# Projection stages write the next product's operand unscaled; the root of the norm multiplies the results

**Trace summary.** The page is one execution under the profiler, slowest core; times in us unless marked ns, Lnnn a source line. Parts: engine busy times, 40 slices in busy tenths (PEclk is TensorE's granted clock), DMA queues, the critical chain, the costliest instruction groups (busy, mean ns, idle before and its releaser), DMA issues.

```text
span 2451.8 us, 37299 instructions
## 1 busy us (share of the span) xinstructions
PE 2331.3 (95%) x14226; PEld 2063.5 (84%) x14226; DVE 1586.6 (65%) x2327; ACT 1271.1 (52%) x1383; POOL 226.6 (9%) x53
## 2 busy tenths in 40 slices
PE   6999988999999999989899988977999999999999
PEld 6999977888888887878788767867888888888888
DVE  6777766777777776666566665655556555655566
ACT  6556554666666665454566575354333333433343
POOL 4777720000000000000000000000000000000000
PEclk9999999999999999999999989989999999999999
DMA  5444444444444443536344422532555555555556
GB/s 221 172 172 173 172 162 173 172 163 171 156 156 167 156 161 128 191 137 236 142 154 147 144 86 86 188 120 69 187 188 188 188 190 188 188 189 188 189 190 223
DMA packets 57408, 409.16 MB, mean 167 GB/s; under 512 B 6496, under 2 KB 6624, under 8 KB 8544
## 3 DMA queue, kind: packets, MB, share of 16 engines
q1 hardware_dynamic: 57312, 407.82, 46.7%
HBM read 405.70 MB, written 2.10 MB: 166 GB/s over the span
## 4 chain that ended last, share of the span: by engine, by line
PE 87%; ACT 4%; DVE 4%; issue 3%; DMA 1%; SPq 0%; DVEq 0%; ACTq 0%
PE G L347 23%; PE G L346 23%; PE G L345 11%; PE G L348 11%; PE G L354 4%; PE G L355 4%; PE G L356 4%; DMA RAW<-stream_dram 1%; ACT HI L323 1%; PE A L976 1%; PE A L964 1%; PE A L1003 1%; DVE LO L330 0%; DVE HN L454 0%; PE A L978 0%
## 5 line engine op out<-in xcount | busy, mean ns | idle before, releaser
L323 ACT ACTIVATE HI<-RAW 128x2048 fp32r<-128x2048 f32 x381 | 728.1, 1913 | 838.3 <-DMA RAW<-stream_dram 835.1
L330 DVE TENSOR_TENSOR LO<-RAW,HI 128x2048 fp32r<-128x2048 f32 x332 | 760.2, 2290 | 327.4 <-ACT HI L323 325.9
L347 PE MATMUL G<-HX,HI 128*128 128x512 f32 x2056 | 834.0, 406 | 41.4 <-DVE HX L473 21.4
L346 PE MATMUL G<-HX,HI 128*128 128x512 f32 x2056 | 819.2, 398 | 0.0
L345 PE MATMUL G<-HX,LO 128*128 128x256 f32 x2056 | 576.6, 280 | 0.0
L348 PE MATMUL G<-HX,LO 128*128 128x256 f32 x2056 | 575.1, 280 | 0.0
L345 PEld LDWEIGHTS G<-HX,LO 128*128 128x128 f32 x2056 | 390.4, 190 | 95.3
L348 PEld LDWEIGHTS G<-HX,LO 128*128 128x128 f32 x2056 | 391.8, 191 | 86.4
L347 PEld LDWEIGHTS G<-HX,HI 128*128 128x128 f32 x2056 | 395.2, 192 | 48.9 <-DVE HX L473 22.9
L346 PEld LDWEIGHTS G<-HX,HI 128*128 128x128 f32 x2056 | 389.6, 189 | 0.0
L337 POOL TENSOR_TENSOR LO<-RAW,HI 128x2048 fp32r<-128x2048 f32 x49 | 226.3, 4619 | 99.8 <-ACT HI L323 99.3
(11 more groups left out here) (346 smaller groups left out, 2534.5 us busy)
## 6 DMA issues: line engine op xcount, KB each, us to landing
RAW<-stream_dram SPq DMA_DIRECT2D x381, 1024.0 KB, 4.8
X<-x_dram SPq DMA_DIRECT2D x4, 512.0 KB, 5.2
MB<-mem_dram SPq DMA_DIRECT2D x4, 512.0 KB, 5.6
out_dram<-X SPq DMA_DIRECT2D x4, 512.0 KB, 7.7
CON<-constants_dram SPq DMA_DIRECT2D x1, 981.0 KB, 16.4
VEC<-vectors_dram SPq DMA_DIRECT2D x1, 623.5 KB, 17.4
VEC<-vectors_dram SPq DMA_DIRECT2D x1, 272.0 KB, 6.9
CON<-constants_dram SPq DMA_DIRECT2D x1, 64.5 KB, 1.9
```

Source lines behind the costliest of these rows:

```text
L323: nc.scalar.activation(HI[:, c.slot(RING), :], RAW[:, c.slot(RING), :], ACT.Copy).then_inc(hi_ready, 1)
L330: nc.vector.tensor_tensor(LO[:, c.slot(RING), :], RAW[:, c.slot(RING), :], HI[:, c.slot(RING), :].bitcast(F32), ALU.subtract).then_inc(lo_ ...
L346: return nc.tensor.matmul(res, wh, both[:, k, :, :], start=False, stop=last)
L347: nc.tensor.matmul(res, wh, both[:, k, :, :], start=first, stop=False)
```

**Starting point.**

| | before |
|---|---|
| median of 3 runs | 2457.18 us |
| the profiled execution | 2453.64 us |
| its span in the profile | 2451.8 us |
| TensorE busy | 2331.3 us, 95% |
| VectorE busy | 1586.6 us, 65% |
| ScalarE busy | 1271.1 us, 52% |
| mean granted clock of TensorE | 0.979 |
| chain that ended last | PE 87%, ACT 4%, DVE 4%, issue 3%, DMA 1% |

**Computes.**

```python
def rms_norm(x, g):
    y = x * lax.rsqrt(jnp.mean(x * x, axis=-1, keepdims=True) + EPS)
    return y * g

x = x + conformer_conv(rms_norm(x, conv_norm), ...)       # ends in (..) @ w_out
x = x + hgrn2_mixer(rms_norm(x, hgrn_norm), ...)          # h @ w_in, 16 heads, (..) @ w_out
h = rms_norm(x, g_mix)                                    # h @ w_in, two attentions
x = x + concatenate([o_nsa, o_gla]) @ w_out
hq, hm = rms_norm(x, g_cross), rms_norm(mem, g_mem)       # hq @ w_cq, hm @ w_ck, hm @ w_cv
x = x + cross_attention(hq, hm) @ w_co
hf = rms_norm(x, g_ffn)
gg, uu = split(hf @ w_gu, 2)
x = x + (silu(gg) * uu) @ w_down
```

**Change tried.** A projection stage that feeds a norm now also writes the next operand, one tile at a time, as its results are added to X: ScalarE copies gain times X, without the root, to the high part in the buffer that the stage doesn't read (HX or HXB), and VectorE writes the low part. The root goes to a new tile RS, and each result of the following products is multiplied by it after eviction (`evict_scaled`), in 217 places: 80 in hgrn, 13 and 32 in the two mix stages, 4 in cross, 88 in the FFN. The first two chunks of a stage follow a plan (`gemm_ahead`) in which the matmuls for the sums stand between products. hgrn's heads write the output projection's operand into HXB, each two heads later, and the last head's small matmuls stand among the first products of that projection. Besides, the last two gates of the conv stage stand earlier on ScalarE, and the loads of mem wait for hgrn's output projection to end.

```diff
+        def gemm_ahead(pe, c, r, h, plan, operand):
+            for part in plan:
+                if not isinstance(part, tuple):
+                    part(pe)
+                    continue
+                m, k0, k1 = part
+                if k0 == 0:
+                    wait(pe, lo_ready, c + m + 1)
+                    wait(pe, g_free[(r + m).slot(NG)], (r + m).turn(NG))
+                pe.wait_ge(h_ready, h + k1)
+                for k in range(k0, k1):
+                    mm = product(halves(r + m), c + m, k, operand, k, k == 0, k == KT - 1)
+                if k1 == KT:
+                    mm.then_inc(mm_done, 1)
+        def evict_scaled(dve, c, r, out):
+            evict(dve, c, r, out)
+            taken(dve, r)
+            nc.vector.tensor_tensor(out, out, RS[:], ALU.mult).then_inc(scaled, 1)
...
+            def plan(self, cut=KT - 1):
+                return [(0, 0, cut), self.sums, (1, 0, cut), (0, cut, KT), (1, cut, KT)]
...
         class Project:
...
-                def square(r, ft):
+                def feed(r, ft):
                     taken(act, r)
                     wait(act, n_ss, ft + self.n.sq(-1))
                     nc.scalar.activation(SQ[:, ft.slot(2), :], tile(X, ft), ACT.Square).then_inc(n_sq, 1)
+                    nc.scalar.activation(tile(self.feeds[:, :, 0, :], ft), tile(X, ft), ACT.Copy,
+                                         scale=vec(self.n.gain, ft)).then_inc(n_hx, 1)
...
             def dve(self, dve):
+                def low(ft):
+                    wait(dve, n_hx, ft + (self.hx + 1))
+                    nc.vector.scalar_tensor_tensor(tile(self.feeds[:, :, 1, :], ft), tile(X, ft), vec(self.n.gain, ft),
+                                                   tile(self.feeds[:, :, 0, :], ft).bitcast(F32), ALU.mult, ALU.subtract).then_inc(h_ready, 1)
...
-            kv(last)
-            output(last)
-            sums(last)
+            hgrn_out.plan = [(0, 0, 4), lambda pe: kv(last), (0, 4, 14), (1, 0, 4), lambda pe: output(last), (1, 4, 6),
+                             lambda pe: sums(last), (1, 6, 14), (0, 14, 15), (1, 14, 15), (0, 15, 16), (1, 15, 16)]
...
+            parts[0].plan = [(0, 0, 12), lambda pe: sums_x(3), (1, 0, 12), (0, 12, 16), (1, 12, 16)]
...
             def result(h, m, out):
-                evict(dve, head_chunk(h, m), head_result(h, m), out)
+                evict_scaled(dve, head_chunk(h, m), head_result(h, m), out)
...
             activate(0)
             for g in range(len(TWOS)):
+                if g == 1:
+                    gate(KT - 2)
+                if g == 3:
+                    gate(KT - 1)
...
-                if g == 3:
-                    gate(KT - 2)
...
-                if g == 5:
-                    gate(KT - 1)
...
-            norm_hg.root(act)
-            norm_hg.high(act)
...
-            norm_hg.scale(dve)
```

More of the change, by code:

```diff
@@ L77 @@
 START = [(0, 2), (2, 4), (4, 8), (8, 12), (12, 16)]
-FILLS = [START, TWOS, EVEN, EVEN, EVEN, EVEN, EVEN, EVEN, EVEN[:1], EVEN]
+ONES_ = [(k, k + 1) for k in range(16)]
+FILLS = [START, TWOS, ONES_, ONES_, ONES_, EVEN, EVEN, ONES_, EVEN[:1], ONES_]
 H_CONV, H_CONVY, H_HG, H_HGY, H_MIX, H_MEM, H_MIXY, H_CROSS, H_CO, H_FF = [
@@ L403, in evict, with was_scaled @@
                                     ALU.add).then_inc(g_free[r.slot(NG)], 1)
+        def evict_scaled(dve, c, r, out):
+            evict(dve, c, r, out)
+            taken(dve, r)
+            nc.vector.tensor_tensor(out, out, RS[:], ALU.mult).then_inc(scaled, 1)
+        def was_scaled(eng, n):
+            wait(eng, scaled, n + 1)
         def taken(eng, r):
@@ L431, in hn, with root @@
             def hn(self, k):
-                return k + KT // GRP * self.n + (len(START) - KT // GRP if self.n else 0)
+                return k + (len(START) if self.n else 0)
             def roots(self):
                 return self.n - (self.n > 3)
-            def root(self, act):
+            def root(self, act, out=None):
                 act.wait_ge(n_ss, self.sq(KT))
@@ L441, in root, with rooted, sums @@
                 act.wait_ge(n_ln, self.roots() + 1)
-                nc.scalar.activation(RR[:], LR[:], ACT.Exp, scale=-0.5).then_inc(n_rr, 1)
-            def scale(self, dve, between=None):
+                nc.scalar.activation((RR if out is None else out)[:], LR[:], ACT.Exp, scale=-0.5).then_inc(n_rr, 1)
+            def rooted(self, dve):
                 dve.wait_ge(n_rr, self.roots() + 1)
[L447 to L468, removed]
+            def sums(self, pe):
+                mean = A[self.bank][:, 0:T]
+                pe.wait_ge(n_ss, self.sq(KT - 1))
+                nc.tensor.matmul(mean, ONES, LR[:], start=True, stop=False)
+                pe.wait_ge(n_sq, self.sq(KT))
+                nc.tensor.matmul(mean, ONES, SQ[:, (KT - 1) % 2, :], start=False, stop=True).then_inc(n_ss, 1)
+            def plan(self, cut=KT - 1):
+                return [(0, 0, cut), self.sums, (1, 0, cut), (0, cut, KT), (1, cut, KT)]
         def lo_part(dve, hh, src, g, before=0):
@@ L579, in tiles @@
                         if first and j < 2 and self.fill is not None:
-                            if j == 0:
+                            if j == 0 and self.plan is None:
                                 gemm_two(pe, At(self.c0), At(self.r0), self.fill, operand=self.operand)
+                            elif j == 0:
+                                gemm_ahead(pe, At(self.c0), At(self.r0), self.fill, self.plan, self.operand)
                         else:
@@ L607, in tiles @@
                             self.aside[1](act)
-                        if not (last and j + self.ahead > 5):
+                        if not (last and j + self.ahead > 5) and not (first and j < self.done):
                             split_hi(act, At(self.c0 + j + self.ahead, 4, i))
                         if self.n and not (first and j == 0):
-                            square(At(self.r0 + j - 1, 4, i), At(j - 1, 4, i))
+                            feed(At(self.r0 + j - 1, 4, i), At(j - 1, 4, i))
                 apart = int(self.ends or self.ahead > 2)
@@ L626, in tiles @@
                         c, r, ft = At(self.c0 + j, 4, i), At(self.r0 + j, 4, i), At(j, 4, i)
-                        if self.ahead == 2:
+                        if self.ahead == 2 and not (first and j < self.done):
                             split_lo(dve, c + 2)
+                        if self.n and not (first and j == 0):
+                            wait(dve, n_sq, ft + self.n.sq(0))
+                            wait(dve, n_ss, ft + self.n.sq(-1))
+                            nc.vector.tensor_tensor(LR[:], LR[:], SQ[:, (ft - 1).slot(2), :], ALU.add).then_inc(n_ss, 1)
+                            low(ft - 1)
                         wait(dve, mm_done, c + 1)
@@ L632, in tiles @@
                         nc.vector.tensor_tensor(tile(X, ft), tile(X, ft), G[:, r.slot(NG), T:2 * T], ALU.add).then_inc(g_free[r.slot(NG)], 1)
-                        if self.n and not (first and j == 0):
-                            wait(dve, n_sq, ft + self.n.sq(0))
-                            wait(dve, n_ss, ft + self.n.sq(-1))
-                            nc.vector.tensor_tensor(LR[:], LR[:], SQ[:, (ft - 1).slot(2), :], ALU.add).then_inc(n_ss, 1)
                         if self.ahead > 2 and not (last and j + self.ahead > 5):
@@ L657, in build @@
         norm_hg = Norm("hgrn_norm", H_HG, C_HG - 1, 5)
-        conv_out = Project(C_CONVO, R_CONVO, norm_hg, H_CONVY, operand=HXB, ahead=3)
+        conv_out = Project(C_CONVO, R_CONVO, norm_hg, H_CONVY, operand=HXB, ahead=3, feeds=HX)
         SUMS = 3
@@ L1054, in root, with high, head @@
                 nc.scalar.activation(RR[:], LR[:], ACT.Exp, scale=-0.5).then_inc(hg_rr, 1)
-            def head(h, p):
-                c, r = head_chunk(h, 0), head_result(h, 0)
+            def high(p):
+                wait(act, hg_y, p + 1)
+                nc.scalar.activation(tile(HBH, p), YS[:, p.slot(2), :], ACT.Copy).then_inc(hg_hh, 1)
+            def head(h, p, pp):
+                c = head_chunk(h, 0)
                 split_hi(act, c + 2)
+                if not p:
+                    norm_hg.root(act, RS)
                 if p:
@@ L1093, in hgrn_act @@
             for j in range(4):
-                head(At(j), At(j - 1) if j else None)
+                head(At(j), At(j - 1) if j else None, At(j - 2) if j > 1 else None)
             with act.Fori(1, 4) as i:
                 for j in range(4):
-                    head(At(j, 4, i), At(j - 1, 4, i))
+                    head(At(j, 4, i), At(j - 1, 4, i), At(j - 2, 4, i))
             last = At(HEADS - 1)
[L1099 to L1102, removed]
             gate(last)
             keys(last)
-            high(0)
-            high(1)
+            high(last - 1)
+            split_hi(act, At(C_HGO + 2))
+            act.preload_act_table_set("natural_log")
             square(last)
             root(last)
-            high(2)
```

(75 more changed lines are left out.)

137 lines of the change are left out of this document (74 added, 63 removed).

**Effect.** The kernel now needs 1.2% less time.

| | before | after |
|---|---|---|
| median | 2457.47 us (4 runs) | 2428.19 us (4 runs, 2423.46 to 2434.97) |
| ratio to before | | 0.9884, 95% interval 0.987 to 0.9897 |
| the profiled execution | 2453.64 us | 2434.97 us |
| its span in the profile | 2451.8 us | 2433.2 us |
| VectorE busy | 1586.6 us | 1659.2 us |

The kernel is faster by 29 us, 1.2%; 49 us were forecast, and the time lies above the range. The profiled execution is the slowest of the four, 6.8 us over their median. In it the changed kernel gains 18.6 us of span.

What follows compares the result with a forecast made beforehand. TensorE was taken as the bound, busy 95% of the span, losing at stage borders. Gains of 43 (borders), 8 (hgrn's end) and 3 (conv gates) less 5 give 49 us: 2408 us, 2397 to 2424 in 8 of 10 cases.

Steps and rivals of the forecast that it cites:

- hgrn's end: End of hgrn: 5.4 us idle plus about 5 us of slow clock, of which 8 us was taken as gain.
- each of the first three borders: Before hgrn, mix and cross: 8.3 us idle and 2.5 us slow clock saved at each, 10.8 us.
- the give-back: 1 us lost at each of five borders: first chunks end close together, third awaits an eviction, FFN's last operand tiles late.
- the root comes in time: At the borders: the root is first needed at an eviction, some 20 us after the last tile's parts are awaited.
- The conv gates: Conv stage: gates made earlier touch a wait of 6.0 us, of which 3 us was taken as gain.
- the border before the FFN: Cross to FFN: taken to look like the borders before hgrn, mix and cross, so worth 10.8 us.
- the four borders: Before hgrn, mix, cross and FFN: operand chain taken off the path, 43 us gained (4 x 10.8).
- the FFN's late tiles: FFN border: last operand tiles come late, covered by the 1 us given back at each border.
- VectorE's added work in hgrn: hgrn: 80 multiplications make 34 us; VectorE goes from 358.87 to near 395 of 494 us, still under TensorE.
- The rival with the multiplications: 16 hgrn and 8 attention heads: 2.5 us TensorE wait each, 60 us lost, 2468 us; chance of slower 0.03.

Runs made afterwards that it cites:

- the three mends together: Changed kernel with VectorE's hgrn loop written out, addition to X first in cross-attention's output product, and HXB 32 bytes lower: 2404.44 us, ratio 0.9782.

**Why the gain is real, and why it is 29 us and not 49.**

The main cause of the gain is that TensorE multiplies while the last tile, the sums of squares and the root are made. Shown: with TensorE made to do the sums and wait for the root before the first product of hgrn, mix and cross, the kernel took 2459.03 us, a ratio of 1.0012 to the kernel before, where the full change took 2428.19 us, 0.9884. On balance all that was saved was gone again, although scaling and operand writing still stood outside the borders. In the traces these three borders took 28.8 us more than with the change in full, so that against the kernel before they cost 3.3 us and 0.3 us and saved 0.8 us. Some 7 us of the 28.8 (an estimate) are for work that ScalarE does ahead of the root in this order; the rest, some 22 us, is what the early products are worth. That the total came out even is in part chance: what else was gained (9.8 us in conv and at hgrn's end) and what was lost (5.0 us in the heads, 7.0 us in the FFN) nearly cancel.

**Right: each of the first three borders is worth about 10 us, idle time and slow clock together.** The prediction took 8.3 us idle and 2.5 us of slow clock to a border, less 1 us given back: 9.8 us. The starts of the same products in both traces give 7.4, 9.4 and 9.2 us. At hgrn's border the give-back was too small by 2.4 us: behind the two chunks that end together TensorE waited 0.6 us for the last operand tile and 0.6 us for an eviction, and 2.1 us more were lost behind a later wait of 3.3 us for VectorE, after which the clock fell (0.91 from 440 to 460 us). In the execution with the multiplications cut to one column the clock stayed full there, and this border gained 9.5 us.

**Right with less room than said: the root comes in time.** The prediction had the root needed "some 20 us later" than the last tile's parts. At hgrn's border the wait for the last tile ended at 413.9 us, the root was written by 423.4 us, and the first result was multiplied by it at 426.7 us: 12.8 us later, with 3.3 us to spare.

**Right: hgrn's end, 7 us forecast and 7.2 measured**, though the 8 us taken of some 10.4 were a guess, so the size is in part luck. The conv gates were put at 3 us; 2.7 us were gained by the start of conv's projection and 2.2 us were left near its end.

**Wrong: the border before the FFN was counted like the others.** The prediction said that the four borders "look the same", 43 us in all. This one gained 0.9 us. Its operand is not made by a projection of 16 chunks but in the output product of cross-attention, four products some 7 us apart, each with four operand tiles. There the new copies and low parts closed a ring through ScalarE and VectorE of 9.65 us to a product, and TensorE waited 5.4 us for the operand and then ran at a clock of 0.52 for 5 us. With VectorE adding to X first and writing the low parts of the same product last, that stretch gained 8.7 us instead of 0.9, and the kernel took 2424.27 us, 4 us less by the ratios, which its interval does not set apart from none. The prediction had named only "1 us" for the FFN's late tiles.

**Wrong: a chunk was taken to cost the same with the operand in the second buffer.** The prediction had no term for it. HXB, the second buffer, began at byte 196576 of a partition, HX, the first, at 65664, and a chunk took 5.65 us with HXB and 5.57 us with HX, in the FFN 7.2 us together. With HXB 32 bytes lower, at 196544, a chunk took 5.52 us and the kernel 2417.17 us, a ratio of 0.9839 where the change alone had 0.9884: 11 us, the largest of the three by the times. The conv projection read HXB from the same place in the kernel before too, but told little of this: its four matmuls (two k tiles) took 700 ns, against 697 with HX. In the changed kernel they took 707 ns at the same place; why the old place has two paces is open.

**Wrong: VectorE's added work in hgrn was costed as busy time only.** The prediction had VectorE go from 358.87 us to "near 395" of 494 us, under TensorE, and so at no cost. The busy time was well foreseen: with the loop written out it rose from 333.71 to 368.30 us in the same 460 us of the heads. It is not what cost: with the multiplications cut to one column the FFN kept its pace and the pauses stayed, and the kernel took 2424.36 us, its interval overlapping that of the full change. What cost is the loop's branch back. In VectorE's loop over four heads, whose turn grew from 304 to 340 rows of the trace, VectorE stood still for 3.7 us at each of the two branches back, with instruction loads beside it that the kernel before did not have there. The Trainium skill (Runtime: NRT & Kernel Launch, section Instruction fetch mechanics) says that a taken branch whose target lies outside the two pages held forces a fetch before execution goes on. The trace agrees in what can be seen: loads and pauses at both branches, and no pause with the loop written out; which pages were held no run here shows. The heads lost 10.9 us in the profiled execution, about half of it at the lower clock after the pauses, 4.7 to 7.9 us in those of other kernels with the loop, and nothing with the loop written out. In the times that edit gave 2 us (2425.99 us), which its interval does not set apart from none.

**The rival with the multiplications** (60 us lost through the heads' chain) did not come: with the loop written out and the multiplications in full, TensorE was busy 460.00 of 460 us at full clock in hgrn's heads, and in the changed kernel nothing was lost over the mix stages with their 8 heads (0.5 us gained).

With the three mends together the kernel took 2404.44 us, 0.9782 of the kernel before: 25 us less than the change alone, by the ratios, where 20 us were missing of the forecast. So what was missing lies in these three, and a little of the 25 us is more than a loss made good: with HXB moved, a chunk is faster (5.52 us) than the forecast had it. Together the two edits that no interval sets apart alone are worth 14 us (0.9782 against 0.9839 with HXB moved alone).

What stays open: whether the loop's length or its place in the code brings the loads at its branch, whether 64 bytes is the rule for an operand's place, and why single edits gave 17 us by the times and all three 25. The changed kernel's runs spread over 11 us where the kernel before spread over 1.3 us beside them; but beside the experiments the kernel before spread over 7.7 and 9.6 us itself, so the spread is not shown to come from the change. The loop is not its only reason, since 6 us of spread were left without it; that the clock after a pause fell in some executions and not in others can be one part of it.

**What to carry to other kernels.**

Where a norm's root is one number per column of the result, multiply the results and not the operand: the next products then start before the root is known, and the cost is VectorE work that hid under a busy TensorE here. Cost such a change border by border, with the ring of engines that makes the operand there, and not by one border times their number. A loop body that grows and a buffer in a new place are changes too, and busy time shows neither: look for idle time put down to issue at a loop's branch, and compare matmuls per microsecond at full clock.

**What the runs showed of the hardware.**

- The place of a matmul's moving operand set the pace at full clock: 5.65 us to a chunk with the buffer at byte 196576, 5.52 us at 196544, 5.57 us for the other buffer at 65664. Busy share (100%) and granted clock (1.00) were the same in all three. The place alone does not fix it: at 196576 four matmuls took 707 ns in most stages and 700 ns in some.
- VectorE stood still for 3.7 to 4.2 us at a loop's branch back where instruction loads stand beside it. TensorE, which ran dry for 2.4 us at the first of them, then fell to the lower clock in one execution (0.83 over the 20 us around it), and after pauses as long it kept 1.00 in two others.
- A wait of 5 to 8 us for the root brought the clock down as well (0.67 over the 10 us at hgrn's border): the three borders took 28.8 us more for 20.8 us of added waits.
